# Asking for modulation rows earlier, using them later, and moving the feed-forward prefetch, in an eight-core hybrid decoder layer

### What is the reference?

```python
mod = (c @ w_mod[l] + b_mod[l])[:, None, :]
sh1, sc1, g1, sh2, sc2, g2 = jnp.split(mod, 6, axis=-1)
h = rms_norm(x, norm_mix[l]) * (1.0 + sc1) + sh1
...
gm_conv, gm_nsa, gm_lru = jnp.split(jax.nn.sigmoid(h @ w_merge[l] + b_merge[l]), N_BRANCH, axis=-1)
merged = gm_conv * y_conv + gm_nsa * y_nsa + gm_lru * y_lru
x = x + g1 * (merged @ w_out[l])
h2 = rms_norm(x, norm_ffn[l]) * (1.0 + sc2) + sh2
a, b = jnp.split(h2 @ w_ffn_in[l], 2, axis=-1)
x = x + g2 * ((jax.nn.silu(a) * b) @ w_ffn_out[l])
```

### What does the change do?

Three tables change, and the order of issues in SP's loop over heads.

- `ROWS_LATE`: in heads 4 and 5 (five rows each), four and three rows are used after `outputs`, in place of two and two.
- `ROWS_ASKED`: in head `u` SP asks for rows up to the fifth after those used in the heads before: rows 0 to 4, 5 to 6, 7 to 9, 10 to 12, 13 to 15, 16 to 20, 21 to 23, none. Before: 0 to 1, 2 to 4, 5 to 7, 8 to 10, 11 to 15, 16 to 20, 21 to 22, 23. All rows of a head's step stand ahead of its units.
- `AHEAD`: the seven feed-forward units are asked for in heads 0, 1, 5, 6 (two) and 7 (two), before in heads 0 to 6, one each.

What is loaded and computed is the same; in each core 24 rows and seven feed-forward units are asked for in attention as before.

```diff
-        ROWS_LATE = [1, 1, 1, 1, 2, 2, 1, 1]
+        ROWS_LATE = [1, 1, 1, 1, 4, 3, 1, 1]
...
+        ROWS_ASKED = [0] + [min(sum(MOD_ROWS), sum(MOD_ROWS[:u]) + NMP - 1) for u in range(NST)]
+
+        AHEAD = [(0,), (1,), (), (), (), (2,), (3, 4), (5, 6)]
...
-                for n, (v, k) in enumerate(MOD_STEP[u]):
-                    load_mod_row(v, k)
-                    if n == 1:
-                        for name in names[0:2]:
-                            load_unit(name)
+                for n in range(ROWS_ASKED[u], ROWS_ASKED[u + 1]):
+                    load_mod_row(*divmod(KT + n, KT))
+                for name in names[0:2]:
+                    load_unit(name)
                 for name in names[2:]:
                     load_unit(name)
                 if u in (1, 3):
                     load_b_merge((u + 1) // 2)
-                if u < NRLX:
-                    load_unit(UNITS[AT["fi00"] + u])
+                for n in AHEAD[u]:
+                    load_unit(UNITS[AT["fi00"] + n])
```

### Where does the old version spend its time?

One profiled execution on the slowest core, in us unless ns is written; L12 is line 12 of the kernel. 1 busy time (PEld: TensorE's weight loads), 2 busy tenths in 40 slices (PEclk: granted clock), 3 DMA queues, 4 the chain that ended last, 5 costly groups with the idle time before them and its releaser, 6 DMA issues.

```text
span 468.4 us, 5425 instructions; the slowest of 8 cores (459.7 to 468.4 us)
## 1 busy us (share of the span) xinstructions
PE 417.8 (89%) x1935; PEld 309.2 (66%) x1935; DVE 343.9 (73%) x603; ACT 228.1 (49%) x330; POOL 6.5 (1%) x24
## 2 busy tenths in 40 slices
PE   3068989999999799999999996999997899999993
PEld 0056867877788688457566764676542788888872
DVE  3879998852969375999977747493553689989884
ACT  2522226234656768335134331425351878677772
POOL 5000000000000000000000000000000000000000
PEclk9997999999999899999899996899999799999999
DMA  8996850514526139999479999777679399999961
GB/s 229 328 346 210 226 182 1 179 45 140 153 91 179 46 99 296 288 351 313 146 238 320 311 295 314 219 266 240 223 224 307 89 303 338 331 344 309 337 246 45
DMA packets 30268, 107.09 MB, mean 229 GB/s; under 512 B 3361, under 2 KB 4257, under 8 KB 30242
## 3 DMA queue, kind: packets, MB, share of 16 engines
q1 hardware_dynamic: 30242, 106.76, 71.2%
HBM read 106.22 MB, written 0.52 MB: 228 GB/s over the span
## 4 chain that ended last, share of the span: by engine, by line
PE 75%; DVE 14%; ACT 5%; issue 3%; DMA 2%; SPq 0%; DVEq 0%; ACTq 0%
PE PS L1017 19%; PE PS L1000 13%; PE PS L882 11%; PE PS L1232 6%; PE PS L1078 5%; PE PS L943 4%; PE PS L1057 4%; PE PS L856 3%; DVE WM L1267 3%; PE PS L1066 2%; DMA XT<-x_turned 2%; DVE HL L1310 2%; DVE HPL L1305 2%; DVE CACC L1442 1%; PE PS L908 1%
## 5 line engine op out<-in xcount | busy, mean ns | idle before, releaser
L1017 PE MATMUL PS<-RAWU,OWNH 128*128 128x512 f32 x128 | 63.2, 628 | 1.2 <-issue 0.7
L735 ACT ACTIVATE PT<-PS 128x512 f32<-128x512 f32 (+1 forms) x32 | 16.6, 542 | 73.6 <-PE PS L1066 73.5
L1267 DVE CUSTOM_DVE_ANT_0 MP<-MP,CROW,COLS 128x1024 f32<-128x1024 f32 x24 | 30.4, 1280 | 13.9 <-DMA MP<-mod_rest 13.7
L1017 PEld LDWEIGHTS PS<-RAWU,OWNH 128*128 128x128 f32 x128 | 23.3, 198 | 21.7 <-issue 20.7
L367 DVE TENSOR_TENSOR LOU<-RAWU,HIX 128x1024 fp32r<-128x1024 f32 x28 | 33.4, 1221 | 4.0 <-ACT HIX L361 3.9
L856 PE MATMUL PS<-HH,HIU 128*128 128x512 f32 x64 | 26.4, 413 | 6.8 <-DVE HL L1310 6.8
L1442 DVE SCALAR_TENSOR_TENSOR CACC<-CVI,COLS,CACC 128x128 f32<-128x128 f32 x120 | 32.3, 346 | 0.0
L1078 PEld LDWEIGHTS PS<-V,PT 128*128 128x128 f32 x208 | 26.5, 192 | 8.7 <-issue 7.7
L361 ACT ACTIVATE HIX<-RAWU 128x1024 fp32r<-128x1024 f32 x28 | 28.5, 1054 | 3.3 <-DMA RAWU<-units 3.3
L1000 PE MATMUL PS<-HIX,H2H 128*128 128x512 f32 x72 | 28.1, 390 | 0.0
L1000 PE MATMUL PS<-HIX,H2L 128*128 128x512 f32 x72 | 28.0, 389 | 0.0
(11 more groups left out here) (266 smaller groups left out, 913.1 us busy)
## 6 DMA issues: line engine op xcount, KB each, us to landing
RAWU<-units SPq DMA_DIRECT2D x110, 512.0 KB, 8.4
RAWX<-units SPq DMA_DIRECT2D x30, 512.0 KB, 9.1
MP<-mod_rest SPq DMA_DIRECT2D x24, 512.0 KB, 10.2
WM<-mod SPq DMA_DIRECT2D x16, 512.0 KB, 7.9
XT<-x_turned SPq DMA_DIRECT2D x8, 512.0 KB, 9.6
RAWU<-mod_rest SPq DMA_DIRECT2D x8, 512.0 KB, 5.9
BM<-b_merge SPq DMA_DIRECT2D x3, 512.0 KB, 6.3
WAX<-w_ax SPq DMA_DIRECT2D x4, 128.0 KB, 5.2
```

Of the source, the lines that this page charges most:

```text
L1017: last = pe.matmul(out, h[:, k, :], w[:, i, :], start=(k == 0), stop=(k == nk - 1))
L1267: return dve.tensor_tensor_reduce(w, w, CROW[:], 1.0, bias, ALU.mult, ALU.add, out)
```

### What were the times without the change?

| | us |
|---|---|
| time, median of 3 runs (range) | 471.78 (470.78 to 473.18) |
| the profiled execution, device time | 470.12 |
| its slowest core, first to last instruction | 468.4 |
| its fastest core | 459.7 |
| PE busy, of 468.4 | 417.8 (89%) |
| DVE busy | 343.9 (73%) |
| ACT busy | 228.1 (49%) |
| DMA, share of 16 engines | 71.2% |

### What was predicted before the run?

A late row on DVE was taken to stall PE before head 6's scores. Removing 8.66 us less 0.1, with one clock drop left, gives a 463.0 us span, 5.4 under 468.4: 471.8 - 5.4 = 466.4 us, range 462.8 to 469.6.

### Did it help?

New time over old: 0.9848, so faster.

The changed kernel takes 0.9848 of the time before, 95% interval 0.9803 to 0.9893; on the 471.78 us above that is 464.6 us. Its profiled execution took 462.88 us, 7.2 less than the one before, and its slowest core 461.2 us. The forecast was 466.4 us, a ratio of 0.9886, with 462.8 to 469.6 as its range.

The account below looks back on a forecast made before the run.

Parts of the forecast that it names:

- Which stall, and its chain: Head 4: row 13 lands late, DVE waits, small sum's reading stands behind it, PE idles 3.9 us before scores of head 6.
- Its price: Core 6, small sum of head 4 to spread: 8.66 us lost, 3.95 idle and 4.71 slow clock.
- The free distance: From the small sum of head 4 to the spread after the last head, without stall or low clock: 44.89 us.
- The slow clock that is left: One clock fall without a stall, as likely as not per core, costing 2.91 us; left on a late core, chance 0.50.
- The rival of a clock that stays up everywhere: No clock fall on any core once the stall is gone: 463.7 us, chance 0.22.
- The slowest core: Core 2, latest at the small sum (280.00 us), would end at 463.1 us with a clock drop or 460.2 without.
- a low stretch of more than 7 us on the slowest core: Sign that the prediction is wrong: low clock lasting more than 7 us remains on the slowest core.
- Part 1: Rows used later in heads 4 and 5: 3.95 us stall goes, `maxima(6)` holds nobody, output projection's later read costs 0.1 us.
- Part 2: Rows asked earlier: rows 13 to 15 at about 266 us, not 271; costs nothing, rows 18 to 20 up to 3.1 late.
- Part 3: Feed-forward units moved: four asked for together at attention's end, first `wo` units some 3 us later, nothing waits.
- The rule of the Trainium skill: No idle PE gaps, no mid-kernel throughput drop: the clock drop would go with the stall on every core, 463.7 us.

Follow-up runs that it names:

- e1_late: Kernel before with only ROWS_LATE changed (four and three late rows in heads 4 and 5), transfers asked for as before; ratio 0.9938 (0.9875 to 1.0002).
- e2_ask_ahead: Changed kernel with the old ROWS_LATE (two and two late rows), keeping the new order of asking and prefetch; ratio 0.9841 (0.9769 to 0.9913).
- d10_stall_larger: Changed kernel with ten scratch copies on DVE before the small sum's reading in head 4; ratio to the kernel before 0.9998 (0.9949 to 1.0048).
- the third profile: Profile of the changed kernel run a third time, unaltered; that run's ratio to the kernel before 0.9882 (0.9835 to 0.9930).
- the second comparison: Changed kernel, unaltered, against the kernel before on another chip; ratio 0.9882 (0.9835 to 0.9930), or 466.2 us.
- the second profile of the kernel before: Kernel before run again with no edit, eight more cores profiled; ratio 1.0009 (0.9973 to 1.0045).
- l55_all_late: Changed kernel with all five rows of heads 4 and 5 used after outputs; no ratio, distance 47.32 and 47.35 us where the clock stayed up.
- r_after2: Changed kernel run a third time with no edit, on another chip; ratio to the kernel before 0.9882 (0.9835 to 0.9930), or 466.2 us.
- l00_all_early: Changed kernel with no late rows in heads 4 and 5; no ratio, distance 44.92 to 44.94 us on five of eight cores.
- e3_prefetch_only: Kernel before with only the feed-forward prefetch moved to heads 0, 1, 5, 6, 6, 7, 7; no ratio, stall 0.16 to 1.26 us on six cores.

### Why was the prediction right, and where a step missed?

- *Which stall, and its chain.* Borne out. Moving the late row away by either way frees PE at the scores of head 6 (`e1_late`, `e2_ask_ahead`), and a stall of the same length at the same place gives the old time (`d10_stall_larger`).
- *Its price.* 8.66 us on core 6, 3.95 idle and 4.71 slow clock. The free distance was put at 44.89 us and measured at 44.93 or 44.94, so the price stands to 0.05 us. Ten copies gave 3.52 us idle and 3.7 to 4.7 slow clock.
- *The slow clock that is left.* This is the step that missed, in its chance and its size. I took a fall on each core "to be as likely as not" and priced it at 2.91 us from core 4. It came on 4 of 24 cores, one at 2.84 us and three at about 4.5. The rival of a clock that stays up everywhere, given 0.22, is what the first profile shows; the third profile had two cores with a fall, and its slowest core ended at 463.2 us, against 463.0 forecast. The forecast also counted falls on the two late cores alone. With a chance of one in six on each of eight independent cores, some core has one in 1 - (5/6)^8 = 0.77 of the executions (my estimate), and the slowest core then is mostly one of these. The first comparison fits that: in four of the six executions behind its ratio, those of 464.5 to 466.8 us, the slowest core had a mean clock of 0.964 to 0.971, in the two of 462.8 and 462.9 us 0.975 and 0.976. Those four were not traced, so where their clock was low isn't known. That the forecast lies 0.2 us from the second comparison is thus partly luck: its chance for a core was too high and its price mostly too low.
- *The slowest core.* It was core 1: small sum at 280.09 us, distance 44.93, and 136.18 us from there to the end, together 461.2. The forecast had 280.00, 47.80 and 135.29. The first term held by the kind of core, not by its number: the late one was core 2 before. The last is 0.9 us longer than I had it. I had named a low stretch of more than 7 us on the slowest core as a sign against me; it came, behind attention: half clock for 10.2 us from 354.1 us. Whether it cost the 0.9 us isn't shown: cores 4 and 7 had 6.8 us of half clock there and took 136.6 and 136.0 us, and in the second profile of the kernel before this last part took 134.9 to 136.7 us.
- *Part 1.* The diagonal ended and `maxima(6)` began at 287.96 us, 7.83 us after the small sum was read, and nothing waited (I had 7 to 9). In head 6 I took 0.1 us, and the distance leaves at most 0.05. That this cover is nearly used up is shown by `l55_all_late`. That transfers alone would do, and that late rows alone wouldn't, the prediction did not say; it counted the two parts together.
- *Part 2.* Rows 13 to 15 went out at 265.31 us (forecast 266) and landed within 8.6 us, where I had taken the longest landing seen, 15.4. Rows 18 to 20, for which the range kept 3.1 us, weren't late: DVE's idle time ahead of all 24 rows is 0.2 us.
- *Part 3.* On core 6 the first `wo` matmul came 336.55 us after the start, 12.63 us after the spread, as before (345.74 - 333.11 = 12.63). The four units together cost nothing there.
- *The rule of the Trainium skill* that the prediction cites ("TensorE: Matmul & The Clock Gate", section "Why this matters for your kernels"): without idle gaps of PE, throughput doesn't drop in the middle of a kernel. The trace of core 7 of `r_after2` disagrees: its clock fell after 13.70 us without a gap. Still, with that rule one would have forecast 463.7 us, nearer to the first comparison (464.6) than my 466.4 and further from the second (466.2).

### What carries over to other kernels?

When one engine's program puts a transfer's consumer ahead of a reading that another engine waits for, a late transfer is on the critical path however small its own work is. Ask for it earlier before moving anything on the engine: by the ratios that alone gave the whole gain here, and moving the rows alone less than half. Price a stall of PE by a distance between two marks that every core runs, since the slow clock behind it can cost more than the idle time (3.15 us behind 1.68 us here), and compare with a core that doesn't have the stall. And count how many cores or executions support a guess about the clock: one core was too few.

### What was not expected?

- So short a stall is enough: 1.68 us of idle PE was followed by half clock for about 7 us on seven cores and 10 on one, while 0.17 us cost next to nothing (0.05 us) on seven of eight. In between, 0.80 us (core 6 of `l00_all_early`) and 0.99 us (core 6 of `e3_prefetch_only`) were followed by half clock for 6.8 us, 0.65 us (core 0 of `e3_prefetch_only`) wasn't, and 0.46 us at the scores of head 7 (core 7 of `e1_late`) was.
- A fall of the clock without any stall comes on some cores and not on others that run the same instructions in the same kernel, and where it came it often cost the same: 49.44 to 49.48 us of distance on three cores of the changed kernel and four of `e2_ask_ahead`. What decides between them stays open.
- A landing fell from 11.8 to 14.0 us to 6.9 to 8.6 us for rows asked for 5 us earlier, right behind the bias row, where three units and two rows had stood in between. So a landing time read from a full queue is mostly not the transfer's own: at the 334 GB/s of the earlier trace rows 512 KB take 1.6 us (an estimate).
